# Issuing the odd weight units from ScalarE's queue instead of SyncE's

## The diff under test

Units 0 to 6 and all even units are still issued by SyncE. Odd units from 7 on are issued by ScalarE, on its own queue. ScalarE does so in `upto`: behind its part of unit m (nothing for an `ada` unit, two casts for another) it waits until unit m - 1 is done and issues unit m + 5, if that is odd and at least 7. The condition on a unit, that the one 6 before it is done, is the same as before.

```diff
+AHEAD = RING - 1
+BY_ACT = 7
...
+        def weights(n):
+            kind, i, j = STREAM[n]
+            if kind == "end":
+                return w2_d[FB - 1, i, :, UNIT // 2 * j:UNIT // 2 * (j + 1)]
+            return source[kind][i, j, :, 0:UNIT]
...
         @block.sync
         def _(sp):
             sp.dma_start(cols[:, :], cols_d).then_inc(cols_in, 16)
-            for n, (kind, i, j) in enumerate(STREAM):
+            for n in range(len(STREAM)):
+                if n % 2 and n >= BY_ACT:
+                    continue
                 if n >= RING:
                     sp.wait_ge(unit_done, n - RING + 1)
-                if kind == "end":
-                    src = w2_d[FB - 1, i, :, UNIT // 2 * j:UNIT // 2 * (j + 1)]
-                else:
-                    src = source[kind][i, j, :, 0:UNIT]
-                sp.dma_start(raw_of(n), src).then_inc(raw_in[n % RING], 16)
+                sp.dma_start(raw_of(n), weights(n)).then_inc(raw_in[n % RING], 16)
...
+            def load(n):
+
+                if n % 2 and BY_ACT <= n < len(STREAM):
+                    act.wait_ge(unit_done, n - RING + 1)
+                    act.dma_start(raw_of(n), weights(n)).then_inc(raw_in[n % RING], 16)
+
             def upto(n):
 
                 while done[0] < n:
                     m = done[0]
                     done[0] += 1
                     if STREAM[m][0] == "ada":
+                        load(m + AHEAD)
                         continue
                     act.wait_ge(raw_in[m % RING], raw_count(m))
                     for p in PIECES_OF[m]:
...
                         act.copy(flat(w_hi[:, place(p, HI_CHUNKS), :]), raw_piece(p)).then_inc(hi_ok, 1)
+                    load(m + AHEAD)
```

## The computation

```python
cond = jax.nn.silu(c)
mod = cond @ ada_w[i] + ada_b[i]
sh1, sc1, g1, sh2, sc2, g2 = [t[:, None, :] for t in jnp.split(mod, 6, axis=-1)]
h = rmsnorm(x, ln1_g[i]) * (1.0 + sc1) + sh1
o = swa_sink_mixer(h, a_w_qkv[slot], a_q_norm[slot], a_k_norm[slot], a_sinks[slot], rel_bias)
x = x + g1 * (o @ w_o[i])
h = rmsnorm(x, ln2_g[i]) * (1.0 + sc2) + sh2
x = x + g2 * (jnp.square(jax.nn.relu(h @ mlp_w1[i])) @ mlp_w2[i])
```

## Baseline

| | before |
|---|---|
| time, median of 3 runs (us) | 717.33 (717.2 to 717.89) |
| profiled execution, its own time (us) | 716.21 |
| span of its slowest core, core 5 (us) | 714.4 |
| spans of the 8 cores (us) | 710.8 to 714.4 |
| TensorE matmul busy | 585.9 us, 82% |
| VectorE busy | 571.8 us, 80% |
| ScalarE busy | 346.2 us, 48% |
| GpSimd busy | 37.5 us, 5% |
| moved by DMA | 237.55 MB, mean 333 GB/s |
| share of SyncE's queue (q1) | 235.48 MB, 96.4% of 16 DMA engines' span |
| share of ScalarE's queue (q10) | 1.61 MB, 0.9% |

### One profiled run, no edit

How to read it: one execution, slowest core, us unless ns; L and a number is a source line. 1 busy time by engine, 2 the same in 40 slices (tenths; PEclk the granted TensorE clock), 3 DMA queues, 4 the chain that set the end, 5 groups by cost and what they waited for, 6 DMA issues and landing times.

```text
span 714.4 us, 7243 instructions; the slowest of 8 cores (710.8 to 714.4 us)
## 1 busy us (share of the span) xinstructions
PE 585.9 (82%) x2520; PEld 461.5 (65%) x2520; DVE 571.8 (80%) x565; ACT 346.2 (48%) x476; POOL 37.5 (5%) x33
## 2 busy tenths in 40 slices
PE   3689999797776649676665897998989898998997
PEld 3588878676555437454455685776767676776775
DVE  1786887977869999878879886887777788778776
ACT  3013140244453223333316675775757676775774
POOL 0030112040121000000000000000000000000000
PEclk9999877789898856988965999999989999999999
DMA  8999999999999999999999999999999999999993
GB/s 254 342 347 342 333 336 343 339 345 338 340 339 346 336 320 347 343 347 340 337 340 344 343 347 332 341 343 346 345 328 340 345 342 345 333 343 346 344 325 117
DMA packets 33263, 237.55 MB, mean 333 GB/s; under 512 B 3878, under 2 KB 3910, under 8 KB 4684
## 3 DMA queue, kind: packets, MB, share of 16 engines
q1 hardware_dynamic: 32976, 235.48, 96.4%
q10 hardware_dynamic: 252, 1.61, 0.9%
HBM read 236.56 MB, written 0.52 MB: 332 GB/s over the span
## 4 chain that ended last, share of the span: by engine, by line
DMA 52%; DVE 16%; PE 13%; issue 9%; ACT 5%; POOL 3%; DVEq 0%; SPq 0%; ACTq 0%; POOLq 0%
DMA raw<-in_w 30%; DMA raw<-in_ada 9%; DMA raw<-in_qkv 8%; DVE acc L789 7%; DMA raw<-in_wo 6%; DVE w_lo L747 5%; ACT w_hi L564 4%; PE ps L391 3%; PE ps L419 3%; PE ps L397 3%; PE ps L392 3%; POOL xt L1001 3%; PE ps L461 1%; DVE acc L774 1%; ACT relu L705 1%
## 5 line engine op out<-in xcount | busy, mean ns | idle before, releaser
L747 DVE TENSOR_TENSOR w_lo<-raw,w_hi 128x1024 fp32r<-128x1024 f32 x272 | 320.6, 1221 | 102.2 <-ACT w_hi L564 98.7
L564 ACT CAST w_hi<-raw 128x1024 fp32r<-128x1024 f32 x272 | 271.2, 1047 | 257.4 <-DMA raw<-in_qkv 111.6
L391 PE MATMUL ps<-w_hi,act_hi 128*128 128x512 f32 x448 | 194.7, 435 | 56.3 <-ACT w_hi L564 51.0
L789 DVE SCALAR_TENSOR_TENSOR acc<-raw,cond,acc 128x1024 f32<-128x1024 f32 x154 | 189.7, 1280 | 10.2 <-DMA raw<-in_ada 8.6
L392 PE MATMUL ps<-w_hi,act_lo 128*128 128x512 f32 x448 | 189.9, 424 | 0.0
L397 PE MATMUL ps<-w_lo,act_hi 128*128 128x512 f32 x448 | 153.6, 433 | 1.5 <-DVE w_lo L747 1.2
L391 PEld LDWEIGHTS ps<-w_hi,act_hi 128*128 128x128 f32 x448 | 94.2, 210 | 89.2 <-issue 62.8
L397 PEld LDWEIGHTS ps<-w_lo,act_hi 128*128 128x128 f32 x448 | 89.9, 208 | 35.2 <-DVE w_lo L747 17.1
L392 PEld LDWEIGHTS ps<-w_hi,act_lo 128*128 128x128 f32 x448 | 93.8, 209 | 19.7
L391 PE MATMUL ps<-w_hi,hid_hi 128*128 128x512 f32 x128 | 51.9, 406 | 1.1 <-ACT w_hi L564 1.0
L419 PEld LDWEIGHTS ps<-ones,acc 128*128 128x128 f32 x240 | 39.2, 256 | 18.3 <-DVE acc L794 8.0
(11 more groups left out here) (94 smaller groups left out, 270.9 us busy)
## 6 DMA issues: line engine op xcount, KB each, us to landing
raw<-in_w SPq DMA_DIRECT2D x94, 1024.0 KB, 15.0
raw<-in_ada SPq DMA_DIRECT2D x88, 1024.0 KB, 14.7
raw<-in_qkv SPq DMA_DIRECT2D x24, 1024.0 KB, 14.8
raw<-in_wo SPq DMA_DIRECT2D x16, 1024.0 KB, 14.6
raw<-in_w SPq DMA_DIRECT2D x4, 512.0 KB, 11.6
xt<-in_xt ACTq DMA_DIRECT2D x1, 1536.0 KB, 10.6
out_y<-y SPq DMA_DIRECT2D x2, 256.0 KB, 2.0
cols<-in_cols SPq DMA_DIRECT2D x1, 61.5 KB, 7.2
```

Source lines behind the costliest of these rows:

```text
L391: pe.matmul(ps[:, bank, :], hi[:, k, :], w_hi[:, at_hi + k - a, :], start=first and k == 0, stop=False)
L564: act.copy(flat(w_hi[:, place(p, HI_CHUNKS), :]), raw_piece(p)).then_inc(hi_ok, 1)
L747: dve.tensor_tensor(flat(w_lo[:, place(p, LO_CHUNKS), :]), raw_piece(p), flat(w_hi[:, place(p, HI_CHUNKS), :]).bitcast(F32), ALU.subtract) ...
L789: ins = dve.scalar_tensor_tensor(dst, src[:, e, :], c, dst, ALU.mult, ALU.add)
```

## A guess before measuring

The prediction took the kernel to be bound by its weight stream, with no gain in rate from two queues. It summed 717.3 + 0.7 (second norm) + 1.2 (tail) to 719.0 us, with a range of 712 to 727 us.

## Timing with the edit

New time over old: 1.0225, so slower.

The change makes the kernel slower: 734.09 us (733.37 to 735.17) against 717.61 us (717.2 to 719.44) for the kernel before on the same chip, a ratio of 1.0225 with a 95% interval of 1.021 to 1.0241. The profiled execution took 735.17 us, its span on the slowest core, core 3, is 733.4 us, and the spans of the eight cores are 726.0 to 733.4 us.

A forecast was written before the change was run, and what follows sets the result against it.

The forecast's parts named there:

- the weight stream sets the time: Whole kernel: DMA engines are busy all the time from 400 to 500 us at 342 GB/s, no compute engine is full.
- two queues move no more than one: Whole weight stream: no gain in rate expected, as 333 GB/s with two queues at 9 to 11 us against 342.
- ScalarE's 36 us of issuing cost nothing: On ScalarE: about 110 issues of 0.33 us, 36 us in all, lie off the path; a third of its time is free.
- two units share the engines and land close together, at no cost but at the end: Along the stream: odd units on a second queue land close to even ones; the only cost is at the last halves.
- the hold at the second norm costs 0 to 2 us: After the last `wo` unit: ScalarE is held 21 us against 15 us outstanding; the stream loses perhaps 0 to 2 us.
- The tail of 1.2 us: At the end: the last two half units land together, so one VectorE half of 1.23 us follows the last landing.

## Afterwards

### Why the prediction was wrong

The main cause of the outcome: the kernel lives on some five units being outstanding in front of VectorE, which takes them in order, and a second queue, issued by an engine with other work, breaks that in two ways. A unit on an emptier queue lands ahead of older ones, so VectorE gets the older ones late and frees slots late; and ScalarE comes to its issue late where other work holds it. Either way too little is outstanding and the DMA engines run dry for a few us: their rate fell from 341 to 242.5 GB/s at 60 to 76 us and from 343.5 to 276 at 380 to 405 us. With only five of the early units (7 to 15) on ScalarE's queue the kernel took 0.89% longer, with only the nine units that ScalarE issued late it took 0.53% longer, and with both 1.1%. The change itself takes 2.25% longer. So these two effects are shown for about half of the loss; the other 96 odd units alone cost 0.64%, by a cause that stays open.

Point by point:

- **That the weight stream sets the time** was right. The compute engines' busy times are unchanged, and the transfer time lost in the three stretches where the rate fell is 12.4 of the 16.5 us. (The mean of 324 instead of 333 GB/s is no evidence of its own: with the same bytes it only restates the time.)
- **That two queues move no more than one** was right. In the MLP (405 to 600 us) the rate was 338 GB/s after and 341 before. The Trainium skill, "DMA: Bandwidth & Descriptors", section "Issuing engines are not separate DMA queues", says that transfers started by different engines run on the same 16 DMA engines and interleave; by that, the trace agrees: from 450 to 600 us the two queues took 49.7 and 49.6% of the engines' time.
- **That ScalarE's 36 us of issuing cost nothing** held in the main. Busy time says nothing of it, as it doesn't count issues. But VectorE's wait for ScalarE's casts is 98.7 us in both kernels, and the wait that grew in its accumulation is for data, from 8.6 to 23.7 us. A smaller cost isn't excluded: before each of its issues ScalarE now waits for VectorE, and the part of VectorE's waits in which data had landed and ScalarE hadn't begun its cast grew from about 18.5 to 23.5 us (medians of the cores), most of it at two units early in the MLP.
- **That two units share the engines and land close together, at no cost but at the end**, is the step that failed first. I had seen two queues as two streams in step. At the start they aren't: SyncE's queue held several older units, ScalarE's was empty, and unit 7 took 11.3 us from issue to landing while unit 6, issued 3.4 us earlier, took 22.4. VectorE was then 6 us late. This term wasn't in the sum at all, and it measures 6.4 us (0.89%), by the kernel with only units 7 to 15 moved. The Trainium skill, "DMA: Bandwidth & Descriptors", section "Queues, rings and completion order", says that each DMA engine takes turns between the queues that have work, a packet at a time; by that, the trace agrees: from 28 to 31 us the two queues took 52.7 and 49.3% of the engines' time, whatever stood in each, so the shorter a queue is, the sooner a unit on it lands.
- **That the hold at the second norm costs 0 to 2 us** had the right place and the wrong size. The prediction put 0.7 us into its sum; the 4.9 us of transfer time lost from 380 to 405 us are the term. I counted 15 us of outstanding work and two even units as cover for the 21 us in which the norm holds ScalarE. But the issue of unit 117 is 18.5 us late, and the even units are cover only until VectorE reaches unit 117: it then waited 10.25 us, freed no slot, and stopped SyncE too. Two more odd units stood behind it in ScalarE's program. With the nine late units back on SyncE that dip was gone, 341 instead of 276 GB/s.
- **The other holds** I didn't look at. In attention, at 245 to 300 us, 2.9 us of transfer time were lost, and units 69, 75 and 81 were issued 4.1 to 5.4 us late. Late issue is a part of it at most: on one chip the rate in this stretch was 337.5 GB/s with only units 7 to 15 moved, 328 with only the nine late ones moved, and still 326.5 with all odd units moved but these nine.
- **The tail of 1.2 us** from the last half units landing together isn't seen: they landed 1.1 us apart after and 1.3 before (on the slowest core of each), and from unit 125 to the last VectorE took 299.9 us after and 301.6 before.

What stays open: the other 96 odd units cost 0.64% alone, with no dip at 60 to 76 or at 380 to 405 us. Between units 59 and 100 VectorE took some 3 us more than with only the five early and the nine late units moved. A lower rate with two queues in use may be a part: in the MLP it was 338 against 340 GB/s on one chip, but 334 in both cases on another. So may ScalarE's waiting before its issues: VectorE's waits for casts begun after their data had landed were 23.7 us with these 96 alone. No run separates them. The full change exceeds the sum of its two shares by half a per cent, which is within the intervals.

### What to carry to other kernels

Where a ring of buffers is drained in order and the DMA engines are already full, as here, one queue in stream order can be worth more than two: a second queue with work of its own took half of the engines' time for a younger transfer while older ones waited. Before moving issues to an engine, list for each transfer when its slot comes free and when that engine gets to it; one late transfer blocks the ring for all, and its neighbours only cover as many slots as are ahead of the consumer. What counts as reserve is what is outstanding when the next hold begins: a delay that cost nothing by itself (unit 17, 8.8 us late) sits on the same reserve as one that does.

### What the runs showed of the hardware

A transfer's time from issue to landing depended on what stood in its own queue, and a younger one could land first. With 1 MB units of 8 KB rows and the DMA engines fully busy, it was 15.8 us on one queue, and 20.9 against 11.6 us on two queues of unequal depth, while each queue had about half of the engines' time (52.7 and 49.3%). In step, in the MLP, both queues show 14.9 us, no different from the 15.0 of one queue. The chips differed by more than some of the effects here: the kernel before took 717.6 us on one and 727.4 on another, where the kernels tried moved 334 to 336 GB/s in the MLP instead of 338 to 341.
